# One pool of four PSUM banks for the attention sums and the projection units

## What was changed

The four banks become one pool. The assignment is made once, when the program is built, by walking the work in PE's order. A unit takes, among the banks that no running set holds, the one whose last write lies furthest back. The first step of a set takes a bank for O and then one for D by the same rule, and the set holds both until its last step. Before its first write, each user waits for the readers of the bank's last user, which can now be a set or a unit. The order of instructions on every engine is kept.

```diff
--- before.py
+++ after.py
@@ -410,9 +410,7 @@
     sqB = [in_xT(3, 0, 6144, 512).rearrange("p (n c) -> p n c", n=4), in_xT(1, 4, 2048, 512).rearrange("p (n c) -> p n c", n=4)]
     svB = [xT[:, 1, 4 + i, :].rearrange("p (n c) -> p n c", n=4) for i in range(2)]
     scores = [es.enter_context(nc.psum_tensor("scores%d" % i, [128, 2, 512], F32)) for i in range(2)]
-    bankO = es.enter_context(nc.psum_tensor("ps_o", [128, 512], F32))
-    bankD = es.enter_context(nc.psum_tensor("ps_d", [128, 512], F32))
-    bankU = [es.enter_context(nc.psum_tensor("ps_u%d" % i, [128, 512], F32)) for i in range(2)]
+    banks = [es.enter_context(nc.psum_tensor("ps_%d" % i, [128, 512], F32)) for i in range(4)]
 
 
     m_const = tally("const_in", 16)
@@ -498,7 +496,11 @@
 
     def held(st):
 
-        return st["kind"] in ("d16", "acc")
+        return (st[0] if isinstance(st, tuple) else st["kind"]) in ("d16", "acc")
+
+    def sums(st):
+
+        return [banks[ubank[("sum " + x, setkey(st))]] for x in "OD"]
 
     def gated(u):
 
@@ -518,12 +520,31 @@
         last_step[("B", st["T"]) if st["kind"] == "B" else ("A", st["j"])] = st["i"]
 
 
-    ubank, before, busy = {}, {}, [None, None]
-    turn = 0
-    for i, u in [(-1, u) for u in LEAD] + [(i, u) for i in range(NV) for u in units(i)]:
-        ubank[u], before[u] = turn, busy[turn]
-        busy[turn], turn = u, 1 - turn
-        m_un.add(u)
+    ubank, before = {}, {}
+    user, written, live = [None] * 4, [-4, -3, -2, -1], []
+
+    def take(u, now):
+
+        b = min((b for b in range(4) if b not in live), key=lambda b: written[b])
+        ubank[u], before[u] = b, user[b]
+        user[b], written[b] = u, now
+        return b
+
+    now = 0
+    for i in range(-1, NV):
+        for u in (LEAD if i < 0 else units(i)):
+            now += 1
+            take(u, now)
+            m_un.add(u)
+        if 0 <= i < NST:
+            k = setkey(STEPS[i])
+            if STEPS[i]["first"]:
+                live = [take(("sum O", k), now)]
+                live.append(take(("sum D", k), now))
+            written[live[0]], written[live[1]] = now + 1, now + 2
+            now += 2
+            if STEPS[i]["last"]:
+                live = []
 
     ALLU = [u for i in [-1] + list(range(NV)) for u in (LEAD if i < 0 else units(i))]
     ROPEU = [u for u in ALLU if u[0] in ("RQ", "RBQ")]
@@ -733,7 +754,17 @@
 
         w = before[u]
         if w:
-            if w[0] == "Q" and w[1] == 0 and w[2] < 4:
+            if w[0] == "sum O":
+                if held(w[1]):
+                    e.wait_ge(m_ao.sem, m_ao.at[w[1]])
+                else:
+                    e.wait_ge(m_f.sem, m_f.at[(w[1], "u" if w[1][0] == "B" else "uo")])
+            elif w[0] == "sum D":
+                if w[1][0] in ("A", "F16"):
+                    e.wait_ge(m_f.sem, m_f.at[(w[1], "ud")])
+                else:
+                    e.wait_ge(m_ao.sem, m_ao.at[(w[1], "d")])
+            elif w[0] == "Q" and w[1] == 0 and w[2] < 4:
                 e.wait_ge(m_ea.sem, m_ea.at[(w, "spare")])
             elif w[0] in ACTU:
                 e.wait_ge(m_ea.sem, m_ea.at[w])
@@ -745,7 +776,7 @@
                 e.wait_ge(m_sd.sem, m_sd.at[(w, 1)])
             else:
                 e.wait_ge(m_ed.sem, m_ed.at[(w, 0)])
-        return bankU[ubank[u]]
+        return banks[ubank[u]]
 
     def pe_sample_unit(e, u, seen):
 
@@ -908,13 +939,9 @@
                 e.wait_ge(m_v16.sem, m_v16.at[key])
                 if key != (0, 0):
                     e.wait_ge(m_v1.sem, m_v1.at[key])
-        prev, k = (STEPS[i - 1], setkey(STEPS[i - 1])) if st["first"] and i else (None, None)
-        if prev and prev["kind"] in ("A", "F16"):
-            e.wait_ge(m_f.sem, m_f.at[(k, "uo")])
-        elif prev and prev["kind"] == "B":
-            e.wait_ge(m_f.sem, m_f.at[(k, "u")])
-        elif prev:
-            e.wait_ge(m_ao.sem, m_ao.at[k])
+        bankO, bankD = sums(st)
+        if st["first"]:
+            pe_bank(e, ("sum O", setkey(st)))
         e.wait_ge(m_mk.sem, m_mk.at[i])
         p = pT[i % 3]
         for b, (c, n, kb, q) in enumerate(st["blocks"]):
@@ -927,10 +954,8 @@
                 else:
                     out = out[:, q * 128:(q + n) * 128]
                 e.matmul(out, lhsT=v_block(st, h, kb), rhs=rhs, start=(st["first"] and b == 0), stop=True, skip_group_check=True)
-        if prev and prev["kind"] in ("A", "F16"):
-            e.wait_ge(m_f.sem, m_f.at[(k, "ud")])
-        elif prev:
-            e.wait_ge(m_ao.sem, m_ao.at[(k, "d")])
+        if st["first"]:
+            pe_bank(e, ("sum D", setkey(st)))
         for b, (cols, q) in enumerate(st["dens"]):
             n = len(cols)
             step = cols[1] - cols[0] if n > 1 else 1
@@ -963,7 +988,7 @@
 
     def act_unit(e, u):
         kind, j, T, x = u
-        bank = bankU[ubank[u]]
+        bank = banks[ubank[u]]
         if kind in ("RQ", "RBQ"):
             n, b = ROPEU.index(u), rbB if kind == "RBQ" else rb
             e.wait_ge(m_un.sem, m_un.at[u])
@@ -1124,6 +1149,8 @@
                 e.wait_ge(m_lr.sem, m_lr.at[(k, 0)])
                 e.activation(out=md[:, :], in_=md[:, :], func=AF.Exp, scale=-1.0).then_inc(m_lr.sem, 1)
             st = ended(i)
+            if st:
+                bankO, bankD = sums(st)
             if st and st["kind"] == "acc":
                 e.wait_ge(m_pv.sem, m_pv.at[i])
                 e.copy(out=accO[:, st["T"] * 512:(st["T"] + 1) * 512], in_=bankO[:, :]).then_inc(m_ao.sem, 1)
```

## What the kernel has to compute

```python
DILATED_CONFIGS = ((128, 1), (512, 4), (2048, 16))
BAND = 128
...
def _band_partial(q, k, v):
    """Causal banded attention over distances 0..BAND in 128-blocks (current + previous block)."""
...
    sc = jnp.einsum('nbqhgd,nbkhd->nbhgqk', qb, kk) * (HEAD_DIM ** -0.5)
...
    p = jnp.exp(sc - m[..., None])
    den = p.sum(-1)
    o = jnp.einsum('nbhgqk,nbkhd->nbqhgd', p, vv).reshape(n, L, hk, g, dh)
...
def _output(x, oa, ob, ga, gb, w_o, ln_g, ln_b):
    b, s, _ = x.shape
    mix = jnp.concatenate([oa.reshape(b, s, A_W).astype(x.dtype) * jax.nn.silu(ga),
                           ob.reshape(b, s, B_W).astype(x.dtype) * jax.nn.silu(gb)], axis=-1)
    out = jnp.einsum('bse,ed->bsd', mix, w_o)
    return _layer_norm(ALPHA * x + out, ln_g, ln_b)
...
def _prompt_layer(x, w_in, sinks, w_o, ln_g, ln_b):
...
    qa, ka, va, ga, qb, kb, vb, gb = _project(x, pos, w_in)
    parts = []
    for _, d in DILATED_CONFIGS:
        m, den, o = _band_partial(_dilate(qa[:, :, :, None], d), _dilate(ka, d), _dilate(va, d))
        parts.append((_undilate(m, b, s, d), _undilate(den, b, s, d), _undilate(o, b, s, d)))
    oa = _merge(parts)
```

## Where the time went without the edit

| | before |
|---|---|
| median of 3 runs | 1029.62 us (1024.57 to 1041.24) |
| profiled execution | 1027.44 us, span of its slowest core 1025.9 us |
| spans of the 8 cores | 1004.0 to 1025.9 us, granted clock 0.915 to 0.931 |
| PE busy | 828.4 us (81%) |
| DVE busy | 626.2 us (61%) |
| ACT busy | 608.8 us (59%) |
| chain that ended last | PE 48%, DMA 15%, DVE 11%, issue 11%, ACT 9% |

### One profiled run, no edit

How to read it: one execution, slowest core, us unless ns; L and a number is a source line. 1 busy time by engine, 2 the same in 40 slices (tenths; PEclk the granted TensorE clock), 3 DMA queues, 4 the chain that set the end, 5 groups by cost and what they waited for, 6 DMA issues and landing times.

```text
span 1025.9 us, 25086 instructions; the slowest of 8 cores (1004.0 to 1025.9 us)
## 1 busy us (share of the span) xinstructions
PE 828.4 (81%) x8788; PEld 480.5 (47%) x8788; DVE 626.2 (61%) x1282; ACT 608.8 (59%) x989; POOL 50.9 (5%) x78
## 2 busy tenths in 40 slices
PE   2759669869989888788797988799998878888865
PEld 1545435635646546465374534354443434434322
DVE  0315236665775766667756545367665878776786
ACT  1436237756567665477667757567665546565662
POOL 1000000101010110000000000000000000000000
PEclk9979889998999899899899789899999989899888
DMA  9858842576694786765443418227342655542443
GB/s 156 153 131 189 156 108 63 76 163 125 165 147 86 127 154 143 161 119 103 85 125 95 101 51 211 92 63 192 112 140 93 166 161 130 149 133 80 144 141 129
DMA packets 139510, 131.25 MB, mean 128 GB/s; under 512 B 63244, under 2 KB 119836, under 8 KB 137468
## 3 DMA queue, kind: packets, MB, share of 16 engines
q1 hardware_dynamic: 108764, 104.78, 36.7%
q0 software_dynamic: 30624, 24.88, 18.2%
HBM read 115.74 MB, written 37.83 MB: 150 GB/s over the span
## 4 chain that ended last, share of the span: by engine, by line
PE 48%; DMA 15%; DVE 11%; issue 11%; ACT 9%; SPq 4%; DVEq 0%; ACTq 0%; POOL 0%; POOLq 0%
PE ps_u L855 16%; PE ps_u L867 11%; PE ps_u L862 7%; PE scores L891 5%; PE ps_o L929 4%; DMA pkva<-arena 4%; DMA arena<-ca 3%; PE ps_d L945 3%; DMA t_v<-arena 3%; ACT arena L1078 2%; DMA arena<-wA 2%; DMA arena<-arena 2%; DVE arena L1469 1%; DVE arena L1383 1%; SPq L1588 1%
## 5 line engine op out<-in xcount | busy, mean ns | idle before, releaser
L855 PE MATMUL ps_u<-xT_sb,arena 128*128 128x512 bf16 x1024 | 262.2, 405 | 51.0 <-DMA xT_sb<-xT 21.4
L1078 ACT ACTIVATE arena<-scores 128x1024 bf16<-128x1024 f32 (+1 forms) x236 | 238.2, 1015 | 57.8 <-PE scores L891 56.2
L1383 DVE TENSOR_TENSOR arena<-arena 128x1024 bf16<-128x1024 bf16 (+1 forms) x236 | 160.3, 683 | 104.8 <-ACT arena L1078 103.2
L855 PEld LDWEIGHTS ps_u<-xT_sb,arena 128*128 128x128 bf16 x1024 | 97.5, 102 | 175.3 <-issue 87.0
L867 PE MATMUL ps_u<-arena,xT_sb 128*128 128x128 bf16 x2560 | 166.0, 226 | 13.1 <-ACT arena L1023 4.0
L867 PEld LDWEIGHTS ps_u<-arena,xT_sb 128*128 128x128 bf16 x2560 | 153.4, 101 | 25.7 <-issue 23.2
L862 PE MATMUL ps_u<-arena 128*128 128x512 bf16 x512 | 124.6, 393 | 25.5 <-DVE arena L1441 9.9
L929 PE MATMUL ps_o<-arena 128*64 128x128 bf16 (+1 forms) x1616 | 103.9, 247 | 48.1 <-DVE arena L1399 19.4
L891 PE MATMUL scores<-arena 64*128 64x128 bf16 (+1 forms) x1616 | 112.5, 257 | 20.2 <-DMA arena<-t_rotb 12.9
L929 PEld LDWEIGHTS ps_o<-arena 128*64 128x64 bf16 x1616 | 56.9, 115 | 118.5 <-issue 113.9
L1067 ACT COPY arena<-ps_u 128x512 f32<-128x512 f32 x64 | 37.6, 588 | 125.7 <-PE ps_u L855 120.3
(11 more groups left out here) (146 smaller groups left out, 839.6 us busy)
## 6 DMA issues: line engine op xcount, KB each, us to landing
arena<-ca SPq DMA_DIRECT2D x48, 256.0 KB, 5.4
arena<-x SPq DMA_DIRECT2D x21, 512.0 KB, 5.1
y<-arena SPq DMA_DIRECT2D x21, 512.0 KB, 3.0
arena<-c_CS SPq DMA_DIRECT2D x16, 512.0 KB, 5.1
xT_sb<-xT POOLq DMA_DIRECT2D x8, 1024.0 KB, 12.7
pkva<-arena SPq DMA_DIRECT2D x32, 256.0 KB, 4.0
arena<-t_v SPq DMA_DIRECT2D x15, 512.0 KB, 5.6
arena<-ca POOLq DMA_DIRECT2D x48, 128.0 KB, 5.9
```

The lines of the kernel that those rows point to most:

```text
L855: mm = e.matmul(bank[:, :], lhsT=w[:, kc, c:c + 128], rhs=rhs, start=(kc == 0), stop=(kc == 7))
L1078: e.activation(out=pT[i % 3][:, :, lo:], in_=scores[i % 2][:, :, lo:], func=AF.Exp, scale=0.125).then_inc(m_ex.sem, 1)
L1383: e.tensor_tensor(out=p, in0=p, in1=m, op=ALU.mult).then_inc(m_mk.sem, 1)
```

## Measured

The edit saved 1.0% of the run time.

| | before | after |
|---|---|---|
| median | 1029.62 us (7 runs, 1023.83 to 1041.24) | 1019.75 us (7 runs, 1015.49 to 1032.02) |
| ratio, after to before | | 0.9897, 95% interval 0.9852 to 0.9942 |
| spans of the 8 cores in the profiled execution | 1004.0 to 1025.9 us, mean 1016.9 | 998.4 to 1018.1 us, mean 1006.7 |
| DVE busy, ACT busy (slowest core) | 626.2, 608.8 us | 625.4, 607.2 us |

The kernel is 1.0% faster. The first fence shows PE's waits on core 2 of the kernel after, whole span, in the columns of the earlier trace rows. The three banks' names have become one, `ps`. L956 is a step's product with V, L970 its row sum, and L819, L842, L886 and L893 belong to units.

What follows compares the result with a forecast made beforehand. The prediction took TensorE, busy 81% of the span, to bound the kernel through most of it. From 1029.6 us it subtracted 16 us for O and 5 us for units' banks, giving 1009 us, between 994 and 1027 us.

Steps and rivals of the forecast that it cites:

- The term for O: Whole kernel: a set's first product stops waiting for the previous set's reader, 31.9 us in all; half kept, 16 us.
- The clock: TensorE's granted clock: fewer gaps may keep the higher level longer; counted as nothing, offsetting what else returns.
- The term for the units: Mostly mixer B: units' waits for a bank emptied by rotation's multiply or output's add, 21.2 us; a quarter kept, 5 us.
- The strongest way to the other side: Units queue behind O or D, sets behind units; 27 waits returning 1 us longer: about 1057 us; slower by over 2%: 0.04.

## Review

### Why the prediction was right, and where it was not

The prediction had 1009 us with a range of 994 to 1027, by a sum of 16 us from the waits for O and 5 us from the waits for a unit's bank. Measured were 1019.75 us against 1029.62, a ratio of 0.9897 (0.9852 to 0.9942). The way was right, the range held the time, and the gain was half of what was forecast, since its largest term was mis-sized. That the total still came so near is in part luck. Of the 10.0 us by which steps 0 to 235 got shorter, 4.2 came in the first 19 steps, where PE had no wait for O or D, and 5.1 in mixer B, mostly from waits that the sum had not named. (Here and below the traces are cut at the starts of the 236 steps' exponentials: mixer A is steps 0 to 172, mixer B steps 172 to 235. "Half clock" is time at which TensorE was granted 1.2 GHz.)

**The main cause.** The four-bank pool did remove the waits for the readers of O and D, but in the middle of mixer A PE got them back at the next thing in line. Over steps 43 to 172, mean of the 8 cores, they fell from 22.1 to 5.5 us, and all waits of PE together went from 54.1 to 57.0 us: masks 3.1 to 10.1, exponentials 3.2 to 6.8, the sample rows' exponential 7.3 to 10.7, the rotated K 8.9 to 10.7. The stretch took 376.8 us before and 377.4 us after. A second pair of profiles says the same: 375.4 us with the pool in mixer B alone, so with fixed banks here, and 375.1 us with the pool in mixer A alone. On core 2 one such place can be read: a wait of 3.94 us for DVE's add into O became two of 2.41 and 1.88 us for DVE's masks, which stand just ahead of and behind that add in DVE's order, all of them behind a wait of DVE's for cached keys.

**The term for O: 16 us kept of 31.9.** This is the step that failed. The argument allowed that some would return as waits for exponentials, masks or transfers, and kept half without a row that bears on it. In steps 43 to 172, where two thirds of it lay, nothing was kept over the whole. In steps 19 to 43 the waits for O and D fell from 5.7 to 0.7 us and the length from 76.3 to 75.0 us, which is no more than the scatter (the standard errors of these means are 0.8 and 1.1 us). In mixer B they fell from 4.1 to 2.1 us. So at most some 3 us were kept in place of 16.

The middle is not the same throughout. In steps 105 to 172 the pool gained in every pair that was measured, and in steps 43 to 105 it lost in four of five, twice by less than the scatter. Lengths are means of the 8 cores; their standard error is 0.2 to 1.4 us, and up to 2.4 us in the fourth row.

| fixed banks, then pool | steps 43 to 105 | O and D waits removed | steps 105 to 172 | O and D waits removed |
|---|---|---|---|---|
| the kernels before and after | 204.1, 208.2 | 6.2 | 172.7, 169.2 | 10.2 |
| pool in mixer B alone, in mixer A alone | 203.1, 205.8 | 5.7 | 172.3, 169.3 | 10.5 |
| DVE's work on the cached keys cut to an eighth | 200.8, 201.9 | 5.2 | 170.8, 165.8 | 10.0 |
| the masks cut to an eighth as well | 201.3, 202.1 | 7.2 | 168.7, 164.4 | 11.4 |
| nothing cut, two kinds of units a step later | 205.4, 204.9 | 10.9 | 173.2, 167.8 | 12.9 |

Behind step 105 three to five tenths of what was removed was kept, close to the half of the prediction; ahead of it nothing clear of the scatter was.

**Why the waits returned.** The last three pairs of the table asked what holds PE in the middle of mixer A. The pool's gain in steps 43 to 172 was -0.6 us on the full kernel, then 3.9, 3.6 and 5.8 us. The waits for O and D that went were 16.6, 15.2, 18.4 and 23.7 us. So about a quarter of them was kept at best, and no single follow-up wait was the cause: with the masks short, the exponentials took their place (4.8 us with fixed banks, 10.2 with the pool). That ACT and DVE, each working in a fixed order, set the pace of the middle of mixer A fits the waits that grew, but was not shown by a run that takes ACT's load away; that part stays open.

**The clock.** The prediction counted nothing for it and thought that fewer gaps might keep the higher level longer. In one place it cost time in every pair: steps 86 to 90 hold dense work, and took 11.3 to 11.5 us with fixed banks and 12.5 to 12.9 us with the pool, mean of the cores, in all five pairs. On the full kernel their time at 1.2 GHz went from under 0.1 to 4.3 us and PE's busy time from 10.6 to 12.2 us. Steps 148 to 156, two-step sets without units, show the clock taking back a gain. The waits for O and D went from 2.6 us to nothing and those for exponentials rose from 1.1 to 2.4 us. Three cores then took 14.7 to 14.8 us with 3.4 to 6.4 us at half clock, and the other five 16.4 to 16.5 us with 6.8 to 8.8 us; before, the mean was 16.1 us with 5.7 us. With the pool in mixer A alone all 8 cores took 16.5 us, with 8.7 us at half clock. It also went the other way: steps 19 to 27 had 3.4 us at half clock on four cores before, which took 27.2 us, and none on the other four, which took 25.7 to 25.8; after, no core had any and all took 25.3. So of the 1.2 us that this stretch gained on the mean, 0.4 to 0.5 us is left on the cores whose clock was the same.

Over steps 43 to 105 together the clock cannot be told from the waits. They had 41.0 us at 1.2 GHz after, 33.1 before, and took 4.1 us more, but PE's busy time rose by only 0.9 us of that (175.4 to 176.3), and the rest is idle time. With the masks cut, 6.0 us more at half clock came with 0.8 us more time. With the two kinds of units a step later neither the half clock (36.4 and 35.3 us) nor all of PE's waits (31.2 and 31.1) grew by much, and the loss was gone. The Trainium skill, in TensorE: Matmul & The Clock Gate, section "A second HAM failure mode: psum-queue depth-cycling", tells of a kernel whose small idle times between groups of matmuls made the clock go back and forth between its two levels. The trace agrees so far as core 2 went to the lower level at 360.7 us, inside the second of its two waits for masks; that these waits were the reason is not shown.

**The term for the units: 5 us kept of 21.2.** What came beside the term for O was of this size or more (4.2 us in the first 19 steps and part of the 5.1 us in mixer B), but the place and the reason were right only in part. The waits for the output's add did not move (21.8 us before and after, mean of the cores), and those for the rotation's multiply went from 11.6 to 9.3 us, nearly all of it in the first 19 steps. Those steps have no waits for O or D, and there units take turns over up to four banks in place of two: they took 106.9 us before and 102.7 after, and in the other pairs, in the order of the table, 3.6, 3.1, 2.0 and 4.3 us less. Which wait this came from is not settled: with the cached keys' work cut, the waits for the rotation's multiply there were 3.2 us with either set of banks. In mixer B the rule changes little: of 148 units planned there 132 take a bank that a unit had last, and of its 32 sets 27 take for O a bank of the set before. As forecast, a set that holds two banks leaves its units with two. Still mixer B gained 5.1 us (4.3 us with the pool in mixer B alone, though the ratio of that kernel, 0.9991 with 0.9963 to 1.0019, does not show it). In tiles 1 to 3 it comes as about 1 us for a tile, on all 8 cores: 39.4 to 38.4, 42.8 to 42.0, 48.5 to 47.7 us. The waits that went there are two that the sum had not named or had under O: units behind the copy of the transposed K, 3.5 us to none, and products behind mixer B's reader of O, 4.1 to 2.1 us.

**The strongest way to the other side** was that units would queue behind O and D and sets behind units, at 1057 us. It happened in small: up to step 235, mean of the cores, units waited 1.9 us for a reader of O or D, and sets 3.9 us for a reader of a unit's bank. With the transposes of K and the sample rows' units planned a step later, sets on core 3 waited 4.5 us behind a sample unit's add. It never came near the price.

The emptying of the banks was left as it was: DVE and ACT were as busy after as before (625.4 and 607.2 us against 626.2 and 608.8).

### What to carry to other kernels

A wait for a bank in the profile names the last of several things that an instruction asks for; before its microseconds are booked as a gain, read in the timeline what the same instruction asks for next and when that was done. Where the next item stands directly ahead of or behind the releaser in the same in-order engine, as the masks did around the add into O, the gain of a spare bank can be nothing (3.94 us of waiting became 4.29). Compare the sum of all waits over a stretch, not the line that vanished, and PE's busy time beside its time at the lower clock: what a longer time at half clock costs depends on how much work lies under it.

### What the runs showed of the hardware

Steps 86 to 90 hold the same instructions in both kernels, with nearly no waiting. On core 2 they took 11.3 us at 0.99 of the clock and 12.8 us at 0.83. Around them that core spent 10.2 us at 1.2 GHz in both kernels; only the place moved, from 6.8 and 3.4 us ahead of the dense work to 3.4 us and then 6.8 us that reached 4.3 us into it.

More time at half clock did not cost the same everywhere. Steps 86 to 90 had 4.3 us more of it and took 1.6 us more, mean of the cores, while PE's busy time over steps 43 to 105 rose by 0.9 us with 7.9 us more.
